# Query and key slabs of the second retention group with 512-column products

## The diff under test

The query and key slabs of the second group (g = 1) become kind "X". ScalarE copies the first halves of two banks to SBUF (`half_copied`), VectorE adds the second halves (`half_summed`) and frees the banks, then ScalarE swaps out of SBUF and VectorE rotates in SBUF. One VectorE weight operation, `ahead(k, 1)`, moves behind the rotation of the second half of q and the first sum of k. The slabs of the first group stay as they are. With the two slabs wide, the bank turns of the slabs behind them move on by two.

```diff
--- before.py
+++ after.py
@@ -57,7 +57,7 @@
 for _g in range(2):
     SLABS += [("C", "x", "XF"[_g], _g), ("C", "z", "X", _g)]
 for _g in range(2):
-    SLABS += [("D", "q", "F", _g), ("D", "k", "F", _g), ("D", "v", "T", _g), ("D", "z", "X", _g)]
+    SLABS += [("D", "q", "FX"[_g], _g), ("D", "k", "FX"[_g], _g), ("D", "v", "T", _g), ("D", "z", "X", _g)]
 SLABS += [("OUT1", (0, 0), "T", 0), ("OUT1", (0, 1), "T", 0), ("OUT1", (1, 0), "T", 0), ("OUT1", (1, 1), "T", 0)]
 SLABS += [("XA1", "v", "T", 0), ("XA1", "q", "F", 0), ("XA1", "o", "W", 0)]
 NSLAB = len(SLABS)
@@ -66,6 +66,7 @@
 
 
 Z_SLABS = [n for n, s in enumerate(SLABS) if s[1] == "z"]
+D_WIDE = [n for n, s in enumerate(SLABS) if s[0] == "D" and s[1] in "qk" and s[2] == "X"]
 
 
 def slab(stage, part, g=0):
@@ -271,6 +272,8 @@
         h_ready = sem("h_ready")
         dmask_ready = sem("dmask_ready")
         halves_swapped = sem("halves_swapped")
+        d_copied = sem("d_half_copied")
+        d_summed = sem("d_summed")
         early_ms = sem("early_ms")
         last_sumsq = sem("last_sumsq")
         last_root = sem("last_root")
@@ -1119,12 +1122,23 @@
                 act.drain()
                 act.activation(wview(4), wview(4), ACT.Exp, scale=-0.5).then_inc(o_rstd, 1)
 
-            def swap_halves(n, u):
-
-                filled(act, n, u)
+            def half_copied(n, w, u):
+
+                if n in D_WIDE:
+                    filled(act, n, 1, u)
+                    act.activation(blocks(w)[:, 2 * u:2 * u + 2, :], bank_halves(n, u, 0), ACT.Copy).then_inc(d_copied, 1)
+
+            def swap_halves(n, w, u):
+
+                wide = n in D_WIDE
+                if wide:
+                    act.wait_ge(d_summed, 2 * D_WIDE.index(n) + u + 1)
+                else:
+                    filled(act, n, u)
                 for a, b in ((0, 64), (64, 0)):
-                    last = act.activation(rope_tmp[a:a + 64, 2 * u:2 * u + 2, :],
-                                          bank(n, u)[b:b + 64, :].rearrange("p (h t) -> p h t", h=2), ACT.Copy)
+                    src = (blocks(w)[b:b + 64, 2 * u:2 * u + 2, :] if wide else
+                           bank(n, u)[b:b + 64, :].rearrange("p (h t) -> p h t", h=2))
+                    last = act.activation(rope_tmp[a:a + 64, 2 * u:2 * u + 2, :], src, ACT.Copy)
                 last.then_inc(halves_swapped, 1)
 
             def stage_d(g):
@@ -1140,28 +1154,32 @@
                     silu_of_c(1)
                 else:
                     silu(slab("D", "z", 0))
+                half_copied(q, 0, 0)
                 ahead(q, 2)
-                swap_halves(q, 0)
+                swap_halves(q, 0, 0)
                 ahead(q, 3)
+                half_copied(q, 0, 1)
                 ahead(k, 0)
-                swap_halves(q, 1)
+                swap_halves(q, 0, 1)
                 if g:
                     y_high(6)
                 ahead(k, 1)
                 if g == 0:
                     decays(1)
+                half_copied(k, 1, 0)
                 ahead(k, 2)
                 act.wait_ge(q_ready, 2 + 2 * g + 1)
-                swap_halves(k, 0)
+                swap_halves(k, 1, 0)
                 if g == 0:
                     tanhs(1)
                 ahead(k, 3)
                 if g:
                     dm(1, 0)
                     dm(1, 1)
+                half_copied(k, 1, 1)
                 ahead(v, 0)
                 act.wait_ge(q_ready, 2 + 2 * g + 2)
-                swap_halves(k, 1)
+                swap_halves(k, 1, 1)
                 ahead(v, 1)
                 if g:
                     dm(1, 2)
@@ -1901,15 +1919,27 @@
                 if g:
                     gated_c(0)
 
+            def half_summed(n, w, u):
+
+                if n in D_WIDE:
+                    dve.wait_ge(d_copied, 2 * D_WIDE.index(n) + u + 1)
+                    rows = blocks(w)[:, 2 * u:2 * u + 2, :]
+                    dve.tensor_tensor(rows, bank_halves(n, u, 1), rows, ALU.add).then_inc(d_summed, 1)
+                    halves_freed(n, u)
+
             def rope_full(n, u, w, done, i):
 
+                wide = n in D_WIDE
                 dve.wait_ge(halves_swapped, i)
-                src = bank(n, u)[:].rearrange("p (h t) -> p h t", h=2)
                 dst = blocks(w)[:, 2 * u:2 * u + 2, :]
+                src = dst if wide else bank(n, u)[:].rearrange("p (h t) -> p h t", h=2)
                 tmp = rope_tmp[:, 2 * u:2 * u + 2, :]
                 dve.tensor_tensor(dst, src, trig[:, 0:1, :].broadcast_to([P, 2, S]), ALU.mult)
                 dve.tensor_tensor(tmp, tmp, trig[:, 1:2, :].broadcast_to([P, 2, S]), ALU.mult)
-                dve.drain().then_inc(free_of(n, u), 1)
+                if wide:
+                    dve.drain()
+                else:
+                    dve.drain().then_inc(free_of(n, u), 1)
                 dve.tensor_tensor(dst, dst, tmp, ALU.add).then_inc(done, 1)
 
             def gated_d(g):
@@ -1954,21 +1984,28 @@
                 ahead(q, 1)
                 if g:
                     gated_d(0)
+                half_summed(q, 0, 0)
                 ahead(q, 2)
                 rope_full(q, 0, 0, q_ready, 4 * g + 1)
                 if g == 0:
                     dve.wait_ge(conv_hi_ready, 1)
                     dve.tensor_tensor(y_lo[:, 0:4, :], y_src(4), y_hi[:, 0:4, :].bitcast(F32), ALU.subtract
                                       ).then_inc(y_lo_ready, 1)
+                half_summed(q, 0, 1)
                 ahead(q, 3)
                 ahead(k, 0)
-                ahead(k, 1)
+                if q not in D_WIDE:
+                    ahead(k, 1)
                 rope_full(q, 1, 0, q_ready, 4 * g + 2)
+                half_summed(k, 1, 0)
+                if q in D_WIDE:
+                    ahead(k, 1)
                 ahead(k, 2)
                 rope_full(k, 0, 1, k_ready, 4 * g + 3)
                 ahead(k, 3)
                 if g == 0:
                     one_minus_a2(1)
+                half_summed(k, 1, 1)
                 ahead(v, 0)
                 rope_full(k, 1, 1, k_ready, 4 * g + 4)
                 ahead(v, 1)
@@ -2529,11 +2566,12 @@
 
             def stage_d(g):
                 q, k, v, z = (slab("D", c, g) for c in "qkvz")
-                slab_f(q, [0])
+                features = slab_x if q in D_WIDE else slab_f
+                features(q, [0])
                 if g:
                     mean_square_d(0)
-                slab_f(q, [1, 2, 3])
-                slab_f(k)
+                features(q, [1, 2, 3])
+                features(k)
                 slab_t(v)
                 pe.wait_ge(q_ready, 2 + 2 * g + 2)
                 pe.wait_ge(k_ready, 2 + 2 * g + 2)
```

## The computation

```python
def rotary(x, pos, rot_dim, theta):
    ...
    x1, x2, rest = xf[..., :half], xf[..., half:rot_dim], xf[..., rot_dim:]
    out = jnp.concatenate([x1 * cos - x2 * sin, x2 * cos + x1 * sin, rest], axis=-1)
    return out.astype(x.dtype)
...
def retention_chunked(q, k, v, pos):
    ...
    q = rotary(q, pos, d, RET_THETA)
    k = rotary(k, pos, d, RET_THETA)
    ...
    att = jnp.einsum('bhncd,bhnsd->bhncs', qc, kc) * dmask[None, :, None]
    o_intra = jnp.einsum('bhncs,bhnsv->bhncv', att, vc)
    ...
def odd_mixer(xn, pos, w_in, ...):
    h = jnp.einsum('bsd,de->bse', xn, w_in)
    ...
    cx, dq, dk, dv, z = jnp.split(h, splits, axis=-1)
    oc = rglru_branch(cx, ...)
    od = head_group_norm(retention_chunked(heads(dq), heads(dk), heads(dv), pos), ret_gain, ret_bias)
    y = jnp.concatenate([oc, od], axis=-1) * jax.nn.silu(z)
    return jnp.einsum('bse,ed->bsd', y, w_out)
```

## Baseline

| | |
|---|---|
| time, median of 3 runs | 579.92 us (579.83 to 580.16) |
| the profiled execution: its time, its span | 580.43 us, 578.7 us |
| TensorE matmul, weight load busy | 570.1 us (99%), 504.6 us (87%) |
| VectorE, ScalarE busy | 437.7 us (76%), 396.9 us (69%) |
| GpSimd busy | 68.1 us (12%) |
| chain of waits that ended last | PE 97%, DMA 1%, DVE 1% |
| matmuls of the "F" form | 3 x 320, 283 to 286 ns each |
| the two matmuls of the "X" form, most of them | 392 of 512 columns, 400 ns; 392 of 256 columns, 280 ns |
| granted TensorE clock | 0.998 |

### Its profile

The page is one execution under the profiler, slowest core; times in us unless marked ns, Lnnn a source line. Parts: engine busy times, 40 slices in busy tenths (PEclk is TensorE's granted clock), DMA queues, the critical chain, the costliest instruction groups (busy, mean ns, idle before and its releaser), DMA issues.

```text
span 578.7 us, 8863 instructions
## 1 busy us (share of the span) xinstructions
PE 570.1 (99%) x3376; PEld 504.6 (87%) x3376; DVE 437.7 (76%) x692; ACT 396.9 (69%) x608; POOL 68.1 (12%) x76
## 2 busy tenths in 40 slices
PE   8999999999999999999999999999999999999995
PEld 7999989888888888888888889999899988888984
DVE  7888589688847874568777896799998974876763
ACT  6586784596657575557767858969759738566754
POOL 5002005039101000100000001111110100100002
PEclk9999999999999999999999999999999999999999
DMA  8757456556943544564345455326544563356202
GB/s 287 237 162 244 139 184 198 167 160 193 277 163 100 201 146 146 184 227 172 145 146 191 174 175 206 121 91 246 182 146 147 197 235 131 111 204 233 90 1 73
DMA packets 53118, 98.83 MB, mean 171 GB/s; under 512 B 1844, under 2 KB 8532, under 8 KB 53076
## 3 DMA queue, kind: packets, MB, share of 16 engines
q1 hardware_dynamic: 51892, 96.95, 49.4%
q0 software_dynamic: 1024, 1.05, 0.8%
q10 hardware_dynamic: 160, 0.27, 0.1%
HBM read 96.16 MB, written 1.05 MB: 168 GB/s over the span
## 4 chain that ended last, share of the span: by engine, by line
PE 97%; DMA 1%; DVE 1%; ACT 0%; issue 0%; DVEq 0%; SPq 0%; ACTq 0%
PE proj L2077 18%; PE proj L2103 10%; PE proj L2101 10%; PE proj L2102 10%; PE proj L2078 9%; PE proj L2060 7%; PE proj L2062 7%; PE proj L2061 7%; PE head L2307 4%; PE proj L2082 3%; PE proj L2209 1%; PE proj L2081 1%; PE head L2161 1%; DMA x_residual<-in_x_dram 1%; PE proj L2217 1%; PE head L2284 1%
## 5 line engine op out<-in xcount | busy, mean ns | idle before, releaser
L1238 DVE TENSOR_TENSOR w_lo<-raw_weights,w_hi 128x1024 fp32r<-128x1024 f32 x174 | 221.1, 1283 | 79.6 <-ACT w_hi L560 75.7
L560 ACT ACTIVATE w_hi<-raw_weights 128x1024 fp32r<-128x1024 f32 x174 | 182.2, 1056 | 104.3 <-PE proj L2103 47.9
L2077 PE MATMUL proj<-xT,w_hi 128*128 128x512 f32 x392 | 141.5, 400 | 0.0
L2078 PE MATMUL proj<-xT,w_lo 128*128 128x256 f32 x392 | 109.8, 280 | 0.0
L2060 PE MATMUL proj<-xT,w_hi 128*128 128x256 f32 x320 | 91.4, 286 | 0.0
L2062 PE MATMUL proj<-xT,w_lo 128*128 128x256 f32 x320 | 90.6, 283 | 0.0
L2061 PE MATMUL proj<-xT,w_hi 128*128 128x256 f32 x320 | 90.5, 283 | 0.0
L2077 PEld LDWEIGHTS proj<-xT,w_hi 128*128 128x128 f32 x392 | 73.7, 188 | 15.3
L2078 PEld LDWEIGHTS proj<-xT,w_lo 128*128 128x128 f32 x392 | 74.0, 189 | 1.7
L2101 PE MATMUL proj<-w_hi,y 128*128 128x512 f32 x176 | 69.1, 392 | 0.0
L2103 PE MATMUL proj<-w_lo,y 128*128 128x512 f32 x176 | 68.6, 390 | 0.0
(11 more groups left out here) (332 smaller groups left out, 924.9 us busy)
## 6 DMA issues: line engine op xcount, KB each, us to landing
raw_weights<-in_ev_w_in_dram SPq DMA_DIRECT2D x14, 2048.0 KB, 8.8
raw_weights<-in_od_w_in_dram SPq DMA_DIRECT2D x12, 2048.0 KB, 8.1
raw_weights<-in_ev_w_out_dram SPq DMA_DIRECT2D x4, 2048.0 KB, 7.7
raw_weights<-in_xa_wkv_dram SPq DMA_DIRECT2D x4, 2048.0 KB, 7.8
raw_weights<-in_od_w_out_dram SPq DMA_DIRECT2D x4, 2048.0 KB, 8.2
raw_weights<-in_xa_wq_dram SPq DMA_DIRECT2D x2, 2048.0 KB, 8.9
raw_weights<-in_xa_wo_dram SPq DMA_DIRECT2D x2, 2048.0 KB, 7.7
raw_weights<-in_ev_w_in_dram SPq DMA_DIRECT2D x6, 512.0 KB, 8.3
```

Source lines behind the costliest of these rows:

```text
L560: act.activation(ring_quarter(w_hi, n, q), raw_quarter(n, q), ACT.Copy).then_inc(hi_ready, 1)
L1238: dve.tensor_tensor(ring_quarter(w_lo, n, q), raw_quarter(n, q), ring_quarter(w_hi, n, q).bitcast(F32), ALU.subtract).then_inc(lo_ready, 1)
L2077: pe.matmul(both, wh[:, k, :], x[:, :, k, :], start=(k == 0), stop=False)
L2078: pe.matmul(dst[:, 0:S], wl[:, k, :], x[:, 0, k, :], start=False, stop=False)
```

## Timing with the edit

About level: a run takes 0.25% more time than it did.

| | before | after |
|---|---|---|
| time, median of 11 runs | 579.97 us (579.75 to 580.24) | 581.25 us (581.15 to 581.60) |
| after / before, 95% interval | | 1.0025 (1.0017 to 1.0032) |
| span of the profiled execution | 578.7 us | 579.6 us |
| matmuls in the trace | 3376 | 3312 |
| VectorE, ScalarE busy | 437.7, 396.9 us | 440.0, 398.4 us |

The kernel became 1.28 us slower; 579.6 us had been forecast, with a range up to 581.2 us.

The account below looks back on a forecast made before the run. The prediction took TensorE's gapless matmuls as the bound where the change acts: 579.92 us, less 0.56 for the wide products, plus 0.25 for stalls, gives 579.6 us, range 579.0 to 581.2, no measurable change.

Parts of the forecast that it names:

- The gain of the products: Second group's query and key slabs: 512 plus 256 columns replace 3 times 256; eight quarters at 0.07 us save 0.56 us.
- The two places called tight: Key slab wants its bank at 444.14 less 0.2 us, sum ends near 443.85; third key quarter's split 449.0, wanted 449.5.
- The stalls of 0.25 us: Charge for TensorE waiting at the first key bank and the third key quarter's split: 0.25 us added.
- 0.68 us for a sum: VectorE, second group's query and key slabs: four added sums of about 0.68 us each, beside TensorE's path.
- The adverse case of the prediction: Bank and split weights 1 us late at each place, TensorE loses 2 us or more: 581.4 us; slower by over 0.2%: 0.25.

## Looking back

### Why the prediction was wrong

**The main cause.** The change made the kernel slower by 1.28 us (581.25 against 579.97 us) because TensorE stands before the second group's value slab, 1.51 us idle, until VectorE has split the low part off the first quarter of its weights. VectorE works through one list in order. Counted from where VectorE has finished the first group's output, that split ended 8.77 us later in the kernel before (443.17 to 451.94) and ends 13.51 us later in the changed one (442.59 to 456.10). The 4.74 us are in the main the three new sums, each with the drain behind it that releases its banks (0.92 + 0.91 + 0.91 = 2.74 us) and the rotation of the second query half, which the change puts ahead of the split (1.98 us without its wait for GpSimd); about 2 us of waiting behind a GpSimd operation are in both figures. The split had 3.72 us to spare. Counted from the same point TensorE wanted it 0.52 us sooner, after 11.97 instead of 12.49 us: 3.72 - 0.52 - 4.74 = -1.54 us. With the 0.14 us from the end of the split to TensorE's start that is the 1.68 us that the stream of matmuls loses there. Two runs took the wait away: with the same work in another order, sum and split ahead of that rotation, the kernel took 579.74 us, and with the GpSimd operation moved to a later time 579.85 us.

**The gain of the products: right.** The prediction took 0.56 us for eight quarters, from the distance of matmul starts and not from durations that overlap. The trace after shows 0.58 us from the start of the query slab to the end of the key slab. By the summed durations (three matmuls of about 284 ns against 400 + 280 ns) it would have been 172 ns for each of 64 steps, 11 us. The Trainium skill's page "TensorE: Matmul & The Clock Gate", section "Wait — 56ns, not 53.3ns?", puts the fixed cost of a matmul in a back-to-back stream at about 2.5 ns; by it, one matmul less in each of 64 steps would be worth 0.16 us, an estimate. The trace, in which every matmul has a weight load of its own, shows more: 0.58 us / 64 is 9 ns for each matmul saved.

**The two places called tight: they held, narrowly.** The prediction feared for the bank of the first key quarter and for the split of the third. Neither cost more than 0.03 us: the key slab followed the query slab without a gap, and the third quarter's split ended at 448.68 us, with TensorE there at 449.00. The first is on the edge: in the kernel with only the split put back to its old place, 0.26 us were lost at that bank.

**The stalls of 0.25 us: this step failed.** The prediction charged 0.25 us for the two tight places; the runs showed 1.68 us at a third place, before the value slab, and 0.26 us in the output projection. The forecast followed VectorE's list to the third key quarter and stopped there. The next split but one, of the first value quarter, is the one that the diff itself moves behind a rotation and a sum; it was never timed. Its slack of 3.72 us could have been read from the trace of before, and the rotation and the length of a sum from rows of before. The prediction also took 0.68 us for a sum; with the drain behind it, a sum holds VectorE for 0.91 us. The adverse case of the prediction (bank and split weights late by 1 us each at the two tight places, 581.4 us) came close in time by luck: the loss arose at another place.

**GpSimd was not in the sum at all.** VectorE lost about 2 us to GpSimd in this stretch before as well as after: before, a split took 3.25 us instead of 1.22 beside GpSimd's 128 x 1024 operation; after, a rotation multiply took 2.91 us instead of 0.69. With that GpSimd operation moved to a later time the kernel of before did not change (579.84 against 579.98 us), and the changed kernel lost its wait and came to 579.85 us. So the collision is old and was hidden; the change used up the slack that hid it. The added work alone did not stop TensorE: with the collision out of the way the split ended 0.67 us before TensorE's start. The Trainium skill's page "SBUF — State Buffer", section "Who interferes with whom", says that a VectorE instruction with two inputs in SBUF contends with a GpSimd instruction that reads SBUF, that the ports they share are an exclusive lock, and that VectorE with at most one input there, outside its two-port modes, does not contend. The traces agree: the multiply of two SBUF operands ended 0.55 us after GpSimd did, while in the kernel with sum and split ahead of the rotation the sum, with one operand in PSUM, ran in the middle of the same GpSimd operation and took its usual 0.69 us.

**Putting the moved line back is no cure.** With only the split in its old place the kernel took 581.36 us: the split was in time, but the sum that frees the banks for the value slab then came late, and TensorE idled 1.17 us on it. As long as GpSimd stretches what VectorE does there, both have to stand ahead of the rotation.

**What is left of the gain.** Without the wait the three kernels with both slabs wide measured 579.74 to 579.85 us, not told apart from the 579.93 to 579.98 us of before. In their traces 0.58 to 0.61 us are won up to the value slab, and 0.22 to 0.28 us given back in the output projection, behind a stop of 0.43 to 0.45 us on VectorE between the two loops of the group's output. All five traces with both slabs wide have the stop and the loss; the two with narrow slabs and the one with only the query slab wide have neither. That the stop makes the loss fits the times (in the changed kernel the split behind it ends at 500.99, 0.14 us before TensorE's late start at 501.13) but was not tested apart; 16 empty instructions ahead of it did not move it, and its cause is open. That split, too, is stretched by a GpSimd operation beside it, to 2.60 us and before the change to 2.59 us; whether moving that operation would win the loss back was not tried.

### What to carry to other kernels

When a change adds work to an in-order engine, follow that engine's list until its slack is back, not only to the first tight place: note for every operation that another engine waits for when it ends and when it is wanted, and look hardest at lines that the diff moves. A hidden wait, here 2 us of VectorE behind GpSimd, has no price until the slack over it is used up; then it counts. A release that opens the next slab (freed banks, split weights) belongs ahead of work that is wanted later, here the rotation.

### What the runs showed of the hardware

GpSimd also loses when it comes second: its 128 x 1024 operation took 2.41 us where it started beside an idle VectorE (the kernel before, 496.49 us) and 3.07 us where a VectorE split of two SBUF operands was under way (the same kernel, 447.79 us). An fp32r product of 512 columns and one of 256 together took 0.35 us of the stream (8.44 us for 24 such steps), three of 256 columns 0.36 us (8.63 us), each matmul with a weight load of 128 columns: here the columns set the time, and the matmul saved in a step was worth 9 ns.
